# Expert weights as one 8 KB run per partition, rows turned by every eighth column

**Trace summary.** The page is one execution under the profiler, slowest core; times in us unless marked ns, Lnnn a source line. Parts: engine busy times, 40 slices in busy tenths (PEclk is TensorE's granted clock), DMA queues, the critical chain, the costliest instruction groups (busy, mean ns, idle before and its releaser), DMA issues.

```text
span 1169.1 us, 13356 instructions
## 1 busy us (share of the span) xinstructions
PE 1054.1 (90%) x4720; PEld 839.1 (72%) x4720; DVE 849.8 (73%) x697; ACT 574.7 (49%) x604; POOL 238.7 (20%) x213
## 2 busy tenths in 40 slices
PE   2699999999999999259799999999999999999974
PEld 2568888667666778247578888888888888888751
DVE  5678324355465445758999999999999999999916
ACT  0422220333333313116567777777777777777701
POOL 2300000223332324714950000000000000000014
PEclk9699999867568699569999999999999999999987
DMA  9869301310100241537799999999999999999624
GB/s 351 333 253 373 130 1 72 145 37 1 36 0 1 109 168 53 213 129 295 245 334 411 409 402 391 395 384 386 382 397 400 392 393 383 393 384 412 255 87 165
DMA packets 81773, 295.24 MB, mean 253 GB/s; under 512 B 6096, under 2 KB 6192, under 8 KB 81744
## 3 DMA queue, kind: packets, MB, share of 16 engines
q1 hardware_dynamic: 73216, 267.96, 60.1%
q0 software_dynamic: 4832, 17.41, 4.2%
q10 hardware_dynamic: 3696, 9.48, 2.0%
HBM read 277.50 MB, written 17.33 MB: 252 GB/s over the span
## 4 chain that ended last, share of the span: by engine, by line
PE 80%; DVE 12%; DMA 3%; issue 2%; ACT 1%; POOL 1%; SPq 0%; DVEq 0%; ACTq 0%; POOLq 0%
PE ps L891 61%; DVE SPLIT_f32r L1564 3%; PE ps L958 2%; PE ps L1139 2%; PE ps L943 2%; PE ps L1000 2%; DMA RAW_f<-in_w_mod_dram 2%; PE ps L990 2%; PE ps L988 2%; PE ps L975 1%; DVE RG_f L1447 1%; PE ps L966 1%; PE ps L1086 1%; PE ps L875 1%; DVE RG_f L1231 1%
## 5 line engine op out<-in xcount | busy, mean ns | idle before, releaser
L891 PE MATMUL ps<-SPLIT_f32r,RE_f32r 128*128 128x512 f32 x2672 | 650.1, 394 | 19.0 <-DVE SPLIT_f32r L1564 8.9
L891 PEld LDWEIGHTS ps<-SPLIT_f32r,RE_f32r 128*128 128x128 f32 x2672 | 502.8, 190 | 127.0 <-DVE SPLIT_f32r L1564 12.3
L1564 DVE TENSOR_TENSOR SPLIT_f32r<-RAW_f,SPLIT_f32r 128x2048 fp32r<-128x2048 f32 x200 | 473.2, 2385 | 49.2 <-ACT SPLIT_f32r L784 46.1
L784 ACT ACTIVATE SPLIT_f32r<-RAW_f 128x2048 fp32r<-128x2048 f32 x204 | 391.3, 1920 | 169.4 <-PE ps L891 169.4
L573 POOL COPY row_now<-row_idx 128x1 int32 (+1 forms) x17 | 8.0, 472 | 436.3 <-PE ps L1139 436.3
L891 PE MATMUL ps<-RA_f32r,SPLIT_f32r 128*128 128x512 f32 x256 | 81.8, 398 | 3.7 <-DVE RQ_f L1266 3.7
L654 ACT ACTIVATE SPLIT_f32r<-RAW_f 128x2048 fp32r<-128x2048 f32 x14 | 26.7, 1911 | 77.7 <-DMA RAW_f<-in_w_in_dram 52.5
L891 PEld LDWEIGHTS ps<-RA_f32r,SPLIT_f32r 128*128 128x128 f32 x256 | 49.0, 192 | 15.2 <-ACT RQ_f L662 4.0
L891 PE MATMUL ps<-SPLIT_f32r,RA_f32r 128*128 128x512 f32 x192 | 59.2, 390 | 0.0
L1231 DVE SCALAR_TENSOR_TENSOR RG_f<-RAW_f,cond,RG_f 128x1024 f32<-128x1024 f32 x42 | 53.9, 1284 | 5.7 <-DMA RAW_f<-in_w_mod_dram 3.1
L1241 DVE TENSOR_TENSOR SPLIT_f32r<-RAW_f,SPLIT_f32r 128x2048 fp32r<-128x2048 f32 x12 | 27.5, 2293 | 40.1 <-ACT SPLIT_f32r L654 38.9
(11 more groups left out here) (237 smaller groups left out, 1086.8 us busy)
## 6 DMA issues: line engine op xcount, KB each, us to landing
RAW_f<-in_w_gate_dram SPq DMA_DIRECT2D x68, 1024.0 KB, 7.1
RAW_f<-in_w_up_dram SPq DMA_DIRECT2D x68, 1024.0 KB, 7.4
RAW_f<-in_w_down_dram SPq DMA_DIRECT2D x68, 1024.0 KB, 7.1
RAW_f<-in_w_mod_dram SPq DMA_DIRECT2D x24, 1024.0 KB, 8.1
RAW_f<-in_w_in_dram SPq DMA_DIRECT2D x14, 1024.0 KB, 7.3
expert_rows<-RA_f ACTq DMA_DIRECT2D x18, 512.0 KB, 6.8
RQ_f<-in_x_dram SPq DMA_DIRECT2D x2, 2048.0 KB, 11.7
RAW_f<-in_w_out_dram SPq DMA_DIRECT2D x4, 1024.0 KB, 4.7
```

The costliest lines, as they stand in the source:

```text
L784: act.activation(split_piece(n0 % SPLIT_SLOTS, 0), raw_piece(n0 % RAW_SLOTS), ACT.Copy).then_inc(S["split_h"], 1)
L891: ins = pe.matmul(out, lhs[a], rhs[b], start=first and n == 0, stop=last and n == 2)
L1564: dve.tensor_tensor(split_piece(n0 % SPLIT_SLOTS, 1), raw_piece(n0 % RAW_SLOTS), as_f32(split_piece(n0 % SPLIT_SLOTS, 0)), ALU.subtract).t ...
```

**Starting point.**

| What | Value |
|---|---|
| Median of three runs | 1164.2 us |
| Span of the profiled execution | 1169.1 us |
| Expert stage in it | from about 511 to 1128 us |
| 900 to 1100 us: PE busy | 200.00 of 200 us, granted clock 1.00 |
| 900 to 1100 us: DVE, ACT busy | 183.36 us, 148.84 us |
| 900 to 1100 us: DMA share, rate | 1.01, 393 GB/s |
| One 1 MB piece, issue to landing (median) | 7.1 us |
| Longest of the groups: PE L891 matmuls | 2672, 650.1 us |
| ACT high part, DVE low part of a piece | 1920 ns, 2385 ns |

**Computes.**

```python
def expert_block(args):
    xb, e = args                       # xb: 128 rows of 1024
    return (jax.nn.silu(xb @ w_gate[e]) * (xb @ w_up[e])) @ w_down[e]

yb = lax.map(expert_block, (xs, block_e)).reshape(P, D)
```

**Modification.** Partition p of a piece now holds contraction rows 8p+2m and 8p+2m+1, which are neighbours in memory, where it held rows 256m+p and 256m+128+p. To match, tile t of the turned rows is made of columns t, t+8, t+16 and so on, which the transpose reads with a step of 8 float32 (32 bytes). The sum over the 1024 contraction rows is the same sum in another order. `load_piece` serves all of gate, up and down; `turn` serves gathered and hidden rows.

```diff
             def load_piece(slot, w, e, m):
 
                 sp_.dma_start(tiles(raw_piece(slot), 2),
-                              w[0, e, :, :].rearrange("(c p) n -> p c n", p=P)[:, 2 * m:2 * m + 2, :]
+                              w[0, e, :, :].rearrange("(p c) n -> p c n", p=P)[:, 2 * m:2 * m + 2, :]
                               ).then_inc(raw_landed[slot], 16)
...
             def turn(src, up):
+                strided = src.rearrange("p (q c) -> p c q", c=KT)
                 for t in range(KT):
-                    ins = pe.transpose(ps[:, 6 + t // 4, (t % 4) * P:(t % 4 + 1) * P], src[:, t * P:(t + 1) * P],
+                    ins = pe.transpose(ps[:, 6 + t // 4, (t % 4) * P:(t % 4 + 1) * P], strided[:, t, :],
                                        ident[:])
                 ins.then_inc(up, 1)
```

**Outcome.** The edit cost 1.4% of the run time.

With the change the kernel took a median of 1178.74 us (1177.97 to 1184.25, four executions), beside 1164.49 us (1157.77 to 1169.76, four executions) for the kernel before. The ratio is 1.0139 with a 95% interval of 1.0087 to 1.0192. The profiled execution took 1178.93 us, its span is 1177.2 us.

The account below looks back on a forecast made before the run. The prediction took TensorE to set the expert stage's pace, with weight loads pacing its turns. It added 0 us for the longer load runs and 28 us for strided weight loads: 1164 + 28 = 1192 us, range 1160 to 1203.

Parts of the forecast that it names:

- the loads are off the path: 0 us: Expert stage: 8 KB instead of 4 KB load runs change nothing, since no piece is waited for; 0 us.
- The turns are on the path: Expert stage: the turns stand in TensorE's own order, so a longer strided weight load could add 0 to 36 us.
- the load sets the turn's pace: Expert-stage turns: eight transposes take 1.03 us, 129 ns each, paced by back-to-back weight loads, not the streamed identity.
- the 28 us: Expert-stage turns: the estimated added time from strided weight loads, taken as three quarters of their doubling.
- three quarters of a doubling: Turns' strided weight loads: estimate between free and twice as long, as a non-fetching part should stay; about 28 us.
- 36 us: Expert-stage turns: added time if all 280 weight loads took twice as long, 280 x 129 ns.
- 1164 us for the kernel before as a fixed base: Whole kernel: the time before the change, to which the forecast added 28 us.
- its own fastest rival: Expert stage: strided loads free and longer runs landing awaited pieces and gathers sooner, about 1158 us; no separate chance given.
- the 8.9 us named for it: Expert stage: TensorE's whole wait for VectorE, taken as the most that sooner landings could save.
- no change: Whole kernel: a free strided load with nothing gained, 1164 us; the chance of landing within 1% was 0.36.

**Why the prediction was right or wrong.**

The prediction was 1192 us, between 1160 and 1203, slower by over 1% with a chance of 0.57. The first comparison gave 1178.74 us and a ratio of 1.0139, inside the range and on the forecast side. That was luck: the four executions fell at the slow end of a spread that the unchanged kernel has as well, and the mechanism of the forecast is not there.

**The main cause of the measured difference is TensorE's granted clock in the attention stage, not the change.** In the two profiled executions the stretch from the start of attention to the first expert product took 301.93 us before and 312.27 us after, at a granted clock of 0.71 and 0.65 from 200 to 400 us. The whole difference stood before the first changed instruction was issued, 195.03 us into the stretch before and 205.49 us after. The experts, where the change is, took 612.97 and 612.79 us. The four executions with the change had mean clocks of 0.892 to 0.902. Executed again ten times, the changed kernel took 1149.12 to 1179.28 us, with a median of 1168.54, and the kernel before took 1149.13 to 1183.04 us over 54 later executions. By a straight line through the times of 68 executions against their mean clock, the changed kernel is 0.2 us longer at equal clock, with a standard error of 0.4. The change on its own makes no difference that these times can resolve; the trace puts it at 34.48 against 34.46 us a chunk, 0.3 us in all.

Step by step:

- *TensorE sets the pace of the experts, and the loads are off the path: 0 us.* Held. With the 8 KB runs alone a chunk took 34.46 us, as before, though the queue moved its bytes in 47104 packets and not 73216. With the whole change a gate or down piece landed after 7.2 or 7.3 us instead of 7.1, and from 520 to 1110 us no engine's wait ended last on a weight piece.
- *The turns are on the path.* Held. They stand in TensorE's order, and doing each strided transpose three times over lengthened each chunk by 38.08 - 34.48 = 3.60 us.
- *The weight loads stand back to back, so the load sets the turn's pace.* This step failed, and the 28 us with it. I had divided the 1.03 us of a turn by eight, got 129 ns, and concluded that the loads follow one another. The rows of the kernel before already spoke against it: 280 loads of 143 ns make 40.0 us, but their busy time was 33.4 us, so they lay over one another, and then a longer one needn't move the next start. The strided load took 188 ns and the turn still took 1.04 us. With 24 transposes back to back the last 16 took 112.5 ns each, while each load lasted 193 ns. In place of the 28 us the traces show 0.02 us a chunk.
- *Reading at a step of 32 bytes lengthens the load by three quarters of a doubling.* Mis-sized: it took 188 ns instead of 140, 34% more. The product was off a little too, as three quarters of 36 us are 27 and not 28. The Trainium skill, "SBUF — State Buffer", section "Door 1: The DMA port swizzle", says that each access crossing to a new 16-byte line pays a penalty; the trace agrees for the length of the load, and the turn of 1.04 us shows none of it.
- *1164 us for the kernel before as a fixed base.* This was a hole in the range: three executions of 1157.77 to 1169.76 us hid a spread of 34 us. The range also began at 1160 us, above the 1158 us of its own fastest rival, which by the 8.9 us named for it would be 1155. The outcome that the later runs bear out, no change, was given 0.36.

In attention the clock moved between its two levels, 1.2 and 2.4 GHz: in the trace before it was 0.50 from 260 to 280 us and 1.00 from 420 to 440. The same 160 weight loads (line 1000) had a mean of 226 ns in an execution with 0.80 from 200 to 400 us, of 279 ns in one with 0.71 and of 313 ns in one with 0.65. The Trainium skill, "TensorE: Matmul & The Clock Gate", section "What's actually happening", says that the default state is throttled and that activity releases it. In the experts the trace agrees: with TensorE busy for all of 900 to 1100 us, or for 199.69 us of it in one trace, the granted clock was 1.00. In attention busy time doesn't tell the clock: from 200 to 400 us TensorE counted as busy for 182.47 us with 853 matmuls at a clock of 0.80, and for 198.35 us with only 766 at 0.65. The work itself lasts longer at the lower clock.

One thing stays open: why one execution gets a higher clock in attention than the next. With about 1 us of work added where attention starts, the spread stayed as it was (1151.28 to 1182.60 us). Nothing here shows that the change has a part in it: the ratio was 1.0139 in the first comparison and 0.9935 in the second, so neither interval, drawn from a few executions side by side, covered the spread between sittings.

**What to carry to other kernels.**

When a change acts in one stage, cut both traces at landmarks and compare stages before explaining a ratio; a difference that stands before the first changed instruction runs is not the work of that instruction. Where a stage runs at a varying granted clock, put the times of all executions against their clock, or read the distance between repeats in a steady stretch, which here resolved 0.02 us where the medians of the unchanged kernel lay 14 us apart. An instruction's duration is not its pace. When the durations add up to more than the busy time, the instructions overlap: take the pace from the distance of starts, or from a run that repeats it.

**What the runs showed of the hardware.**

- One unchanged kernel, on one core, ranged from 1149.13 to 1183.04 us, 3%, in 54 executions on two chips. A straight line in the mean granted clock (0.891 to 0.933) leaves 1.4 us of scatter.
- A 128x128 float32 weight load at a step of 32 bytes lasted 188 ns against 140, and a turn of eight transposes took 1.04 us with either. In a turn of 24 the last 16 took 112.5 ns each.
- Weight pieces of 1 MB in 8 KB runs instead of 4 KB runs showed no clear gain in landing at 377 to 393 GB/s in the steady stretch: the median for gate pieces was 7.1 to 7.2 us in three traces with 4 KB runs, and 6.8 to 7.4 us in the four with 8 KB runs and every turn done once.
